# Pre-norm at six stage heads: norm weight and token factor applied together on VectorE, shift added by ScalarE in the rounding step

### What is the reference?

```python
def rmsnorm(x, g):
    xf = x.astype(jnp.float32)
    y = xf * lax.rsqrt(jnp.mean(xf * xf, axis=-1, keepdims=True) + EPS)
    return (y * g.astype(jnp.float32)).astype(x.dtype)

def modulate(h, g_pre, shift, scale):
    return rmsnorm(h, g_pre) * (1 + scale) + shift

def swiglu_half(h, m, k, g_pre, g_post, wg, wu, wd):
    u = modulate(h, g_pre, m[3 * k], m[3 * k + 1])
    y = (jax.nn.silu(u @ wg) * (u @ wu)) @ wd
    return gated_residual(h, y, g_post, m[3 * k + 2], MACARON_WEIGHT)
# mixer: ux = modulate(x, norm_pre[i, 1], mx[3], mx[4]);  mixer(ux @ w_in[i], ...)
```

### What does the change do?

VectorE makes `res * gain * factor` in one `scalar_tensor_tensor`, one instruction per token stream, since `gain` differs between the streams. ScalarE's instruction per stream adds the shift and writes the rounded result straight to `uh`; the separate rounding copy and the wait ahead of it go. The buffer now holds the value without the shift, so VectorE's low part is `(un + shift) - uh`, again a `scalar_tensor_tensor` per stream. The products on PE and their waits are as before.

```diff
+def streams(tok):
+    return [(s, s * CTX - tok[0]) for s in range(2) if s * CTX >= tok[0]]
+
 def prenorm_act(K, act, layer, which, tok, un_buf, uh):
-    t0, tn = tok
+    t0 = tok[0]
     for j in range(8):
         un = un_buf[:, j % 2, :]
         act.wait_ge(K.un_ready.sem, K.un_ready.at(j + 1))
-        for s in range(2):
-            if s * CTX >= t0:
-                a = s * CTX - t0
-                ins = K.nc.scalar.activation(un[:, a:a + CTX], un[:, a:a + CTX], ACT.Identity, scale=K.gain[:, j, s:s + 1],
-                                             bias=K.mod[:, layer, 24 * which + j, s:s + 1])
-                ins.then_inc(K.act_step.inc(), 1)
-        act.wait_ge(K.act_step.sem, K.act_step.own())
-        K.nc.scalar.activation(uh[:, j, t0:t0 + tn], un[:, 0:tn], ACT.Copy).then_inc(K.uh_ready.inc(), 1)
+        for s, a in streams(tok):
+            ins = K.nc.scalar.activation(uh[:, j, t0 + a:t0 + a + CTX], un[:, a:a + CTX], ACT.Identity,
+                                         bias=K.mod[:, layer, 24 * which + j, s:s + 1])
+        ins.then_inc(K.uh_ready.inc(), 1)

 def prenorm_dve(K, dve, layer, which, tok, un_buf, uh, ul):
     def normed(j):
         dve.wait_ge(K.ul_ready.sem, K.ul_ready.own())
-        ins = nc.vector.tensor_tensor(un_buf[:, j % 2, 0:tn], K.res[:, j, t0:t0 + tn], K.bank[6][:, 0:tn], ALU.mult)
+        for s, a in streams(tok):
+            ins = nc.vector.scalar_tensor_tensor(un_buf[:, j % 2, a:a + CTX], K.res[:, j, t0 + a:t0 + a + CTX], K.gain[:, j, s:s + 1],
+                                                 K.bank[6][:, a:a + CTX], ALU.mult, ALU.mult)
         ins.then_inc(K.un_ready.inc(), 1)
     normed(0)
     for j in range(8):
         if j < 7:
             normed(j + 1)
         dve.wait_ge(K.uh_ready.sem, K.uh_ready.at(j + 1))
-        ins = nc.vector.tensor_tensor(ul[:, j, t0:t0 + tn], un_buf[:, j % 2, 0:tn], r32(uh[:, j, t0:t0 + tn]), ALU.subtract)
+        for s, a in streams(tok):
+            ins = nc.vector.scalar_tensor_tensor(ul[:, j, t0 + a:t0 + a + CTX], un_buf[:, j % 2, a:a + CTX],
+                                                 K.mod[:, layer, 24 * which + j, s:s + 1],
+                                                 r32(uh[:, j, t0 + a:t0 + a + CTX]), ALU.add, ALU.subtract)
         ins.then_inc(K.ul_ready.inc(), 1)
```

### What did one profiled run look like?

One profiled execution on the slowest core, in us unless ns is written; L12 is line 12 of the kernel. 1 busy time (PEld: TensorE's weight loads), 2 busy tenths in 40 slices (PEclk: granted clock), 3 DMA queues, 4 the chain that ended last, 5 costly groups with the idle time before them and its releaser, 6 DMA issues. The chain is left out here.

```text
span 2396.2 us, 28723 instructions
## 1 busy us (share of the span) xinstructions
PE 2249.7 (94%) x11753; PEld 1908.0 (80%) x11753; DVE 1229.8 (51%) x1679; ACT 1018.1 (42%) x1525; POOL 224.2 (9%) x139
## 2 busy tenths in 40 slices
PE   5999999998988989999999999999999988889998
PEld 5788888876676768788888788888888776779998
DVE  4544444247769743544444444333324578855554
ACT  5534433254465343544443344222324444555443
POOL 0000000023322300100000000000001332300000
PEclk8999999999999989899999998999998998989999
DMA  6454454212342213255454441333322233333553
GB/s 218 141 173 161 158 172 157 93 56 70 90 123 84 75 53 96 80 168 166 158 169 161 150 136 61 97 97 97 122 96 66 71 107 96 106 118 125 191 177 124
DMA packets 282545, 291.06 MB, mean 121 GB/s; under 512 B 8286, under 2 KB 275502, under 8 KB 282414
## 3 DMA queue, kind: packets, MB, share of 16 engines
q1 hardware_dynamic: 281619, 287.04, 37.3%
q10 hardware_dynamic: 795, 2.18, 0.3%
HBM read 288.02 MB, written 1.18 MB: 121 GB/s over the span
## 5 line engine op out<-in xcount | busy, mean ns | idle before, releaser
L85 ACT ACTIVATE split<-raw 128x1024 fp32r<-128x1024 f32 (+1 forms) x368 | 382.8, 1040 | 940.5 <-PE bank L133 930.9
L93 DVE TENSOR_TENSOR split<-raw,split 128x1024 fp32r<-128x1024 f32 (+1 forms) x304 | 364.8, 1200 | 714.4 <-ACT split L85 714.4
L131 PE MATMUL bank<-uh,split 128*128 128x512 f32 (+1 forms) x1344 | 488.5, 363 | 1.1 <-DVE split L93 1.1
L133 PE MATMUL bank<-uh,split 128*128 128x512 f32 (+1 forms) x1344 | 488.4, 363 | 0.0
L132 PE MATMUL bank<-ul,split 128*128 128x512 f32 (+1 forms) x1344 | 488.3, 363 | 0.0
L133 PEld LDWEIGHTS bank<-uh,split 128*128 128x128 f32 x1344 | 253.9, 189 | 40.2
L131 PEld LDWEIGHTS bank<-uh,split 128*128 128x128 f32 x1344 | 254.1, 189 | 38.5 <-issue 1.5
L132 PEld LDWEIGHTS bank<-ul,split 128*128 128x128 f32 x1344 | 254.0, 189 | 36.5
L131 PE MATMUL bank<-mix_uh,split 128*128 128x512 f32 (+1 forms) x608 | 235.4, 387 | 25.6 <-POOL split L100 15.6
L131 PE MATMUL bank<-hh,split 128*128 128x512 f32 (+1 forms) x704 | 256.6, 364 | 1.0 <-DVE split L93 1.0
L133 PE MATMUL bank<-hh,split 128*128 128x512 f32 (+1 forms) x704 | 255.7, 363 | 0.0
(11 more groups left out here) (227 smaller groups left out, 3004.8 us busy)
## 6 DMA issues: line engine op xcount, KB each, us to landing
raw_mod<-in_w_mod SPq DMA_DIRECT2D x64, 1024.0 KB, 4.8
raw<-in_ffn_w_gate SPq DMA_DIRECT2D x44, 1024.0 KB, 5.1
raw<-in_ffn_w_up SPq DMA_DIRECT2D x44, 1024.0 KB, 5.1
raw<-in_w_in SPq DMA_DIRECT2D x40, 1024.0 KB, 5.1
raw<-in_ffn_w_down SPq DMA_DIRECT2D x32, 1024.0 KB, 4.9
raw<-in_w_out SPq DMA_DIRECT2D x16, 1024.0 KB, 4.9
raw<-in_ffn_w_down SPq DMA_DIRECT2D x16, 768.0 KB, 4.3
decay<-cum_rows SPq DMA_DIRECT2D x48, 256.0 KB, 3.3
```

Of the source, the lines that this page charges most:

```text
L85: ins = K.nc.scalar.activation(K.wh[:, half, 0:kn, :], K.raw[:, slot, 0:kn, half * P:half * P + P], ACT.Copy)
L93: ins = K.nc.vector.tensor_tensor(K.wl[:, half, 0:kn, :], K.raw[:, slot, 0:kn, half * P:half * P + P], r32(K.wh[:, half, 0:kn, :]), ALU.su ...
L131: K.nc.tensor.matmul(bank[:, 0:tn], K.wh[:, half, k, :], h, start=first and k == 0, stop=False)
L133: ins = K.nc.tensor.matmul(bank[:, 0:tn], K.wl[:, half, k, :], h, start=False, stop=last and k == kn - 1)
```

### How fast was the old version?

| | |
|---|---|
| median of 3 runs | 2396.52 us |
| lowest and highest | 2394.71, 2398.04 us |
| the profiled execution's own time | 2397.97 us |
| its span in the profile | 2396.2 us |
| mean granted TensorE clock | 0.965 |
| PE busy | 2249.7 us (94%) |
| DVE busy | 1229.8 us (51%) |
| ACT busy | 1018.1 us (42%) |
| POOL busy | 224.2 us (9%) |

### What did the forecast say?

Stage heads were taken as bound by a ScalarE-VectorE loop, the bound moving to VectorE. Four heads losing about 0.2 us each and 0.8 us back in the latent-only head sum to about zero: 2396.6 us, range 2391.5 to 2401.

### Did it help?

Change in run time: -0.24%.

The changed kernel took 2390.24 us (median of 19 executions, 2384.70 to 2397.53), the kernel before 2396.52 us (19 executions, 2389.51 to 2403.60). The ratio is 0.9976, with a 95% interval from 0.9967 to 0.9984: about 5.8 us faster (3.8 to 7.9). The forecast was 2396.6 us, that is no change, with 2391.5 us at the lowest.

The account below looks back on a forecast made before the run.

Parts of the forecast that it names:

- The bound moves from ScalarE to VectorE: Stage heads: ScalarE sets the 1.66 us tile period before; VectorE's four 256-token instructions set 1.77 us after.
- two terms of the sum: Stage heads: VectorE's new period, 1.77 us, and ScalarE's remaining work, about 1.1 us a tile.
- VectorE's period: Stage-head tile loop: 3 x 0.417 + 0.481 + 0.04 for the wait on its own low part = 1.77 us.
- The other term: Stage heads: ScalarE loses the 0.63 us copy and then needs about 1.1 us a tile.
- forecast loss of 0.2 us in four heads: Four heads: seventh low part about 0.5 us later, PE catching up all but about 0.2 us each.
- forecast nothing in the last mixer's head: Last mixer's head, with half the matmuls: no time lost.
- gave back 0.8 us: Latent-only head: the 0.42 us copy goes and VectorE has one stream, giving about 0.8 us back.
- What PE takes of it: Stage heads: PE, with over 1.25 us of work a tile, catches up all but about 0.2 us of the delay.
- ScalarE's free time has no other taker: Whatever ScalarE gains is not used elsewhere, as its next weight split waits for PE.
- The other outcome that the prediction named: VectorE does not overlap its instructions: 1.96 us a tile, five heads lose about 1.5 us each, about 2404 us.

### Why was the prediction wrong?

**The main cause of the gain.** A stage head is the start of each of the six stages. VectorE and ScalarE normalise eight tiles there, and PE's first pair of products follows them tile by tile, each time behind the low part (`ul`) that VectorE makes last. All six heads became shorter: four by 0.45 us, the last mixer's by 0.75 us and the latent-only one by 1.17 us, 3.75 us in all, from VectorE's first instruction to the last matmul of the first pair of products. These numbers came out the same, within 0.05 us in the sum, in two traces of either kernel. What gives them is above all the separate rounding copy, which left the chain at both ends of a head. With the copy and its wait alone put back on ScalarE, the first low part ended 0.66 us later and the last one 1.38 us later, a head of 512-token products took 18.7 us, against 17.65 with the change and 18.1 before, and the kernel took 2398.8 us, against 2392.1 us of the changed kernel measured beside it: the gain was gone. A smaller part, 0.19 us a head, is the scale operand that ScalarE's instruction lost. The timed executions agree with 3.75 us: 5.8 us (3.8 to 7.9) in the first measurement, whose interval begins just above it, and 4.1 us (0.7 to 7.4) in the second.

**The bound moves from ScalarE to VectorE: right.** For tiles of 512 tokens the prediction said that ScalarE, with its copy, set the pace before and that four VectorE instructions a tile would set a slower one after it. Low parts came 1.65 us apart before and 1.70 us apart after, and ScalarE went from never waiting in the steady part to waiting 0.79 us a tile. With half as many VectorE instructions, each on a whole tile of 512 tokens (and one factor and shift for both streams), the period fell to 1.45 us and the kernel to 2384.7 us, which shows that VectorE's four instructions were the pace. So the loop over tiles of 512 tokens did get slower by 0.05 us a tile, as forecast in sign; the whole gain of these five heads lies outside it. Against the kernel before, the first low part ended 0.47 us earlier, the seventh 0.16 us and the eighth 0.75 us, since the eighth now comes 1.07 us after the seventh and not 1.66: it has neither VectorE's work for a next tile nor a copy ahead of it.

**The step that failed: two terms of the sum were mis-sized, and they decide the sign.** The prediction took 1.77 us for VectorE's period, from 0.417 us for each instruction behind another, and measured was 1.70 us. The changed kernel's groups of DVE (busy us in all, mean ns of one) show why:

```profile
L349 DVE SCALAR_TENSOR_TENSOR mix_ul<-conv_acc,mod,mix_uh 128x256 fp32r<-128x256 f32 x32 | 14.0, 480 | 0.8 <-ACT mix_uh L315 0.8
L339 DVE SCALAR_TENSOR_TENSOR conv_acc<-res,gain,bank 128x256 f32<-128x256 f32 x32 | 13.8, 477 | 2.8 <-PEq L584 2.3
```

One alone takes 0.48 us, as forecast (0.481), but two take 0.87 us, so the second adds 0.39 to 0.40 us, not 0.417. Three such steps a tile make the 0.07 us. The trace of the kernel before had the right price: 0.417 us is the busy time of another line's instructions over their count (48.4 / 116), and that average includes the first of each run, which takes its full 0.48 us. One run of that line:

```profile
1969.95 1.65 DVE L1318 SCALAR_TENSOR_TENSOR bank<-conf_pad,par,bank 128x256 f32<-128x256 f32 x4
```

Here (1.65 - 0.48) / 3 = 0.39 us. The other term was ScalarE: the prediction kept about 1.1 us for its two instructions, measured was 0.91 us. They had lost their scale operand, which the diff shows. With a scale operand of ones given back, one took 588 ns instead of 495, and each head of 512-token products took 0.19 us more. The first low part came at 2.73 us instead of the forecast 2.95, and six periods of 0.07 us less make another 0.42 us: the seventh ended 12.93 us after the start of a head instead of 13.57, and the eighth 14.00 instead of 14.8. The forecast loss of 0.2 us in four heads became a gain of 0.45 us, and the forecast nothing in the last mixer's head a gain of 0.75 us.

In the latent-only head the prediction gave back 0.8 us and measured was 1.17 us. There the copy sat in the pace as well: low parts came 1.00 us apart on average before, 0.91 us with the change, and 1.01 us with the copy put back.

The Trainium skill, page "ScalarE: Activation LUTs", section "What ACT_TABLE_LOAD costs", gives about 93 ns for each per-partition pointer operand of an activation. The measured 588 - 495 = 93 ns agree with it.

**What PE takes of it: right.** The prediction let PE catch up, so that the seventh low part and not the eighth counts where products have 512 tokens. The eighth low part came 0.75 us earlier, but those heads ended only 0.45 us earlier, since PE was still on the matmuls of the seventh tile; in the last mixer's head, with products of half the size, the whole 0.75 us came through.

**ScalarE's free time has no other taker: right as far as the traces show.** It lost 33 us of work, and its next weight split still started behind PE (it waited 2.36 us for it at the layer 0 mixer head, 1.87 us before).

**The other outcome that the prediction named did not happen.** It was that VectorE does not overlap these instructions (1.96 us a tile, 2404 us). Two of them took 0.87 us and not 0.96.

**Reading the pair of traces alone would have misled.** Their spans differ by 8.9 us, of which the heads are 3.75. The first trace of the kernel before had 170 us at half clock (1.2 GHz), that of the changed kernel 152 us. Another trace of the kernel before had 156 us, with none in the two stretches of the layer 0 mixer that had it in the first (mean clock 1.00 there, against 0.91 and 0.92), and another of the changed kernel 148 us. In that second pair the spans differ by 5.5 us, of which the heads are 3.69 us and the rest of the mixers nothing. Over 45 executions of the kernel before and 12 of the changed one on the same chip the mean granted clock was 0.9674 and 0.9668 (standard error of the difference 0.0009), so a better clock does not show. The Trainium skill, page "TensorE: Matmul & The Clock Gate", section "What you observe", says that the transition between the two clocks varies from run to run. The two traces of the kernel before go further: whole stretches at 1.2 GHz stand in one and not in the other.

**What stays open.** The heads account for 3.75 us, and the interval of the first measurement begins at 3.8 us. That the first measurement gave 2390.24 us and the second 2392.13 us is scatter between executions, as far as is known; of the 6.4 us between the forecast and the first, the heads explain 3.75. A fit of the times at equal mean clock gives 4.6 us (3.6 to 5.6), but it favours the changed kernel: in both its traces the last 12 us ran mostly at the lower clock (mean 0.50 over 8 us, against 0.77 and 0.76 before), where PE had 16 matmuls that took 3.65 us instead of 3.55. If all executions are like that, some 3 us are left (an estimate). The same fit gives 1.8 us more than before (0.7 to 2.9) for the kernel with the copy put back, where its heads say about 3.3 us, and this is not explained.

### What carries over to other kernels?

In a pipelined head of a few tiles, price three things apart: the period, the way to the first result, and the way from the last input to the last result. Work taken from an engine's step that is hidden in the period still pays at both ends: here the 0.63 us copy was worth 1.1 us a head with 512-token products, though the period had grown. Take the price of an instruction behind another from the length of a run of them less the first, not from busy time over count, which here gave 0.417 us for 0.39. Where a change drops an operand of an instruction or cuts it in two, reprice that instruction (here 0.09 us for the operand, 0.25 us a tile for the cuts), and settle effects of a few microseconds by the same stretch in repeated traces, not by the difference of two spans. A mean clock over the whole span also counts stretches in which PE has little to do.

### What did the runs show of the hardware?

- An activation of 128x256 with a per-partition scale and bias took 588 ns, with the bias alone 495 ns; two in a row took 1.09 and 0.91 us.
- A `scalar_tensor_tensor` in fp32 took 0.48 us on 256 and 0.75 us on 512 elements a partition, so two halves took 0.87 us where the whole took 0.75. The Trainium skill, page "VectorE: DVE Perf Modes", section "The TRN2 errata — SBUF-src ops pay a fixed extra latency per instruction", says that an instruction that reads SBUF pays a fixed latency, so that many small tiles pay it once per tile. The durations agree that there is a fixed part: (0.75 - 0.48) / 256 is 1.05 ns an element and leaves 0.21 us fixed (an estimate). Back to back, the second half cost 0.12 us more than as part of one instruction.
- The granted clock of one kernel varied between executions from 0.962 to 0.973, and its time with it, by about 1.4 us for each 0.001: a spread of more than 10 us that has nothing to do with the code.
